# Two-block mixer and expert kernel: joints passed tile by tile, layer norm in fewer passes, gathers six ahead

### What does this kernel compute?

```python
def first_block(x, ...):
    for l in range(2):
        h = rms_norm(x, attn_norm[l])
        proj = h @ w_in[l]
        ...                      # mLSTM, latent attention, spatial gating -> y
        x = x + y @ w_out[l]
        x = x + hier_moe(rms_norm(x, ffn_norm[l]), ...)   # 32 experts, top-2 of 8 in one of 4 groups
    return x

def hybrid_layer(x, w_in, ..., w_out, ln_g, ln_b):        # second block, two of these
    proj = jnp.einsum("btd,de->bte", x, w_in)
    ...                          # gated delta rule, gated linear attention -> o
    y = jnp.einsum("bte,ed->btd", o, w_out)
    return layer_norm(DEEPNORM_ALPHA * x + y, ln_g, ln_b)

def layer_norm(x, g, b):
    mu = jnp.mean(x, -1, keepdims=True)
    var = jnp.mean(jnp.square(x - mu), -1, keepdims=True)
    return (x - mu) * lax.rsqrt(var + NORM_EPS) * g + b
```

### What does the change do?

At each joint one tile of x is transposed ahead of the projection in place of three, and each next tile is transposed whole between projection groups, with the additions, norms and copies ordered by tile as well. At the start the loads are issued in another order, and the first transpose waits for x and the constants alone. Between the layers of the second block the first tile's copies out of PSUM stand ahead of the last tile's layer norm. The layer norm takes the mean from sums that the residual instructions accumulate, subtracts it inside the instruction that multiplies by the gain, and squares x minus mean on ScalarE from x itself. The rows of the experts are gathered six blocks ahead into a ring of 6, and overflow blocks come in bit-reversed order (0, 8, 4, 12, 2, ...).

```diff
--- before.py
+++ after.py
@@ -51,14 +51,15 @@
 
 def block_order():
 
+    spread = sorted(range(NOVER), key=lambda j: f"{j:04b}"[::-1])
     order = list(range(6))
     over = 0
     for e in range(6, NE):
         order.append(e)
         if e % 2 and over < NOVER:
-            order.append(NE + over)
+            order.append(NE + spread[over])
             over += 1
-    return order + list(range(NE + over, NE + NOVER))
+    return order + [NE + j for j in spread[over:]]
 
 
 BLOCKS = block_order()
...
@@ -402,7 +404,7 @@
         krot = nat[:, :, MW + AW:MW + AW + 4 * ROPE].rearrange("p t (n f) -> p n t f", n=4)
         tq = nat[:, :, MW + AW + 4 * ROPE:MW + AW + 6 * ROPE].rearrange("p t (n f) -> p n t f", n=4)
         nat_flat = nat[:, :, :].rearrange("p t d -> p (t d)")
-        xg = nat_flat[:, 0:2048].rearrange("p (r d) -> p r d", r=4)
+        xg = [nat_flat[:, 512 * r:512 * (r + 1)] for r in (0, 1, 2, 3, 6, 7)]
         xgT = nat_flat[:, 2048:3072].rearrange("p (q c h j) -> p q c h j", q=2, c=4, h=2)
         yo = va[:, :, :, :].rearrange("p t h d -> p (t h d)").rearrange("p (r d) -> p r d", r=3)
         th, hid, hidT = (ebuf[:, :, :].rearrange("p a s -> p (a s)")[:, n * 256:(n + 1) * 256].rearrange(
@@ -443,11 +445,15 @@
 
             return ap.unsqueeze(1).to_broadcast([ap.shape[0], n, ap.shape[-1]])
 
+        over_at = [b for b in range(NB) if BLOCKS[b] >= NE]
+
         def brought(l, b):
 
-            mine = [c for c in range(NB) if slot_of(c) == slot_of(b) and (BLOCKS[c] < NE) == (BLOCKS[b] < NE)]
-            name = f"moe_w{slot_of(b)}" if BLOCKS[b] < NE else f"moe_over{slot_of(b)}"
-            return sg.sem(name), 16 * (len(mine) * l + mine.index(b) + 1)
+            if BLOCKS[b] >= NE:
+                p = over_at.index(b)
+                return sg.sem(f"moe_over{p % 3}"), 16 * (len(range(p % 3, NOVER, 3)) * l + p // 3 + 1)
+            mine = [c for c in range(NB) if slot_of(c) == slot_of(b) and BLOCKS[c] < NE]
+            return sg.sem(f"moe_w{slot_of(b)}"), 16 * (len(mine) * l + mine.index(b) + 1)
 
         def brought_down(l, b):
 
@@ -455,21 +461,26 @@
             return sg.sem(f"moe_v{slot_of(b)}"), 16 * (len(mine) * l + mine.index(b) + 1)
 
         def run_sync(sp, ahead):
-            for i in range(T):
+            def x_in(i):
+
                 sp.dma_start(x[:, i, :], A["x"][tok(i), :]).then_inc(sg.sem(f"y_in{i}"), 16)
-                if i == 0:
-                    sp.dma_start(cn[:, :], A["consts"][:, 0:4 * P]).then_inc(*did("const", 16))
+
+            x_in(0)
+            sp.dma_start(cn[:, :], A["consts"][:, 0:4 * P]).then_inc(sg.sem("y_in0"), 16)
+            x_in(1)
+            sp.dma_start(prms[:, :, :], A["pc"].rearrange("l p n -> p l n")).then_inc(*did("prm", 16))
+            sp.dma_start(ring[0][:, 0:KD * NA], A["w_a"][0]).then_inc(*did("w_in0", 16))
+            x_in(2)
+            x_in(3)
             sp.dma_start(cd[:, :], A["consts"][:, 4 * P:CN["lvl"]]).then_inc(*did("const", 16))
             sp.dma_start(posi[:, :], A["positions"]).then_inc(*did("const", 16))
-            sp.dma_start(prms[:, :, :], A["pc"].rearrange("l p n -> p l n")).then_inc(*did("prm", 16))
-            sp.dma_start(prbs[:, :, :], A["pb"].rearrange("l p n -> p l n")).then_inc(*did("prm", 16))
+            sp.dma_start(prbs[:, :, :], A["pb"].rearrange("l p n -> p l n")).then_inc(*did("const", 16))
             for l in range(L):
                 def load(n, src, width):
 
                     sp.dma_start(ring[n][:, 0:KD * width], src).then_inc(*did(f"w_in{n}", 16))
 
                 if l == 0:
-                    load(0, A["w_a"][0], NA)
                     load(1, A["w_384"][0, 0], MW)
                 load(2, A["w_384"][l, 1], MW)
                 sp.dma_start(w_uq[:, :, :], A["w_uq"][l].rearrange("(k p) n -> p k n", p=P)).then_inc(*did("w_small", 16))
...
@@ -762,13 +772,11 @@
                         pe.wait_ge(*after(l, "w_in2", 32))
                     rows_group(l, "c", 2, 2 * CW, i, i)
 
-                for i in range(3):
-                    x_tile(i)
-                a_group(0)
-                a_group(1)
-                x_tile(3)
-                a_group(2)
-                a_group(3)
+                x_tile(0)
+                for i in range(T):
+                    if i < T - 1:
+                        x_tile(i + 1)
+                    a_group(i)
                 q_chunk(l, 0)
                 for i in range(T):
                     pe.wait_ge(*emptied(l, "A", i))
...
@@ -1146,15 +1154,17 @@
                     act.activation(nat[:, i, :], x[:, i, :], ACT.Square, scale=1.0 / 32,
                                    accum_out=lnx[:, 3, i:i + 1]).then_inc(*did("ss_f"))
 
-                for i in range(3):
-                    x_squares(i)
-                act.wait_ge(*after(0, "prm", 32))
-                for i in range(3):
-                    halves(l, "xT", i, PC["attn"])
+                x_squares(0)
+                x_squares(1)
+                act.wait_ge(*after(0, "prm", 16))
+                halves(l, "xT", 0, PC["attn"])
+                x_squares(2)
+                halves(l, "xT", 1, PC["attn"])
                 x_squares(3)
+                a_rows(l, 0)
+                halves(l, "xT", 2, PC["attn"])
+                a_rows(l, 1)
                 halves(l, "xT", 3, PC["attn"])
-                a_rows(l, 0)
-                a_rows(l, 1)
                 if l == 0:
                     act.wait_ge(*after(0, "angles", 1))
                     act.activation(trig[:, 0, :, :], ang[:, 3, :, :], ACT.Sin)
@@ -1365,12 +1375,12 @@
 
                 def gather(b):
 
-                    if b >= 4:
-                        pool.wait_ge(sg.sem("moe_turned"), NB * l + b - 3)
+                    if b >= 6:
+                        pool.wait_ge(sg.sem("moe_turned"), NB * l + b - 5)
                     pool.indirect_dma_start(
-                        out=xg[:, b % 4, :], out_offset=None, in_=xn_rows,
+                        out=xg[b % 6], out_offset=None, in_=xn_rows,
                         in_offset=bass.IndirectOffsetOnAxis(ap=rows_ix[:, 0, BLOCKS[b]:BLOCKS[b] + 1], axis=0),
-                        bounds_check=2 * S - 1, oob_is_err=False).then_inc(sg.sem(f"moe_gathered{b % 4}"), 16)
+                        bounds_check=2 * S - 1, oob_is_err=False).then_inc(sg.sem(f"moe_gathered{b % 6}"), 16)
 
                 def over_weights(b):
 
@@ -1379,7 +1389,7 @@
                     pool.indirect_dma_start(
                         out=arena[:, slot_of(b) * WROW:(slot_of(b) + 1) * WROW], out_offset=None, in_=A["w123"],
                         in_offset=bass.IndirectOffsetOnAxis(ap=over_ix[:, j:j + 1], axis=0),
-                        bounds_check=L * NE * P - 1, oob_is_err=False).then_inc(sg.sem(f"moe_over{slot_of(b)}"), 16)
+                        bounds_check=L * NE * P - 1, oob_is_err=False).then_inc(sg.sem(f"moe_over{over_at.index(b) % 3}"), 16)
 
                 def scatter(b):
 
@@ -1390,12 +1400,12 @@
                         in_=yo[:, b % 3, :], in_offset=None, bounds_check=4 * S - 1,
                         oob_is_err=False).then_inc(sg.sem(f"moe_scattered{b % 3}"), 16)
 
-                for b in range(4):
+                for b in range(6):
                     gather(b)
                 pool.wait_ge(*after(l, "over_rows", 1))
                 for b in range(NB):
-                    if b + 4 < NB:
-                        gather(b + 4)
+                    if b + 6 < NB:
+                        gather(b + 6)
                     if b:
                         scatter(b - 1)
                     if b + 5 < NB and BLOCKS[b + 5] >= NE:
...
@@ -1777,17 +1787,14 @@
                     dve.wait_ge(*after(l, "ln_rs", i + 1))
                     ts(nat[:, i, :], x[:, i, :], lnx[:, 2, i:i + 1]).then_inc(*did("ln_done"))
 
-                for i in range(3):
-                    added(l, i)
-                    if i:
-                        xn(i - 1)
-                added(l, 3)
-                xn(2)
-                dve.wait_ge(*after(0, "prm", 32))
-                for i in range(3):
+                added(l, 0)
+                added(l, 1)
+                dve.wait_ge(*after(0, "prm", 16))
+                for i in range(T):
+                    xn(i)
                     halves(l, "xT", i, PC["attn"])
-                xn(3)
-                halves(l, "xT", 3, PC["attn"])
+                    if i < 2:
+                        added(l, i + 2)
                 if l == 0:
                     angles()
                 rank_norms(l)
...
@@ -2064,7 +2070,7 @@
         nat = sb("nat", [P, T, NATW2])
         ka = sb("ka", [P, 4, S])
         egl = sb("egl", [P, T, DH])
-        lns = sb("lns", [P, 4, T])
+        lns = sb("lns", [P, 6, T])
 
         ident, upper, low = cn[:, 0:P], cn[:, P:2 * P], cn[:, 3 * P:4 * P]
         tok = lambda t: slice(t * P, (t + 1) * P)
@@ -2376,12 +2382,11 @@
                 ins.then_inc(*full)
 
             for l in range(L):
```

(120 more changed lines are left out.)

### What does the profiler show before the change?

One profiled execution on the slowest core, in us unless ns is written; L12 is line 12 of the kernel. 1 busy time (PEld: TensorE's weight loads), 2 busy tenths in 40 slices (PEclk: granted clock), 3 DMA queues, 4 the chain that ended last, 5 costly groups with the idle time before them and its releaser, 6 DMA issues.

```text
span 2022.8 us, 24822 instructions
## 1 busy us (share of the span) xinstructions
PE 1901.1 (94%) x9590; PEld 1132.4 (56%) x9590; DVE 789.5 (39%) x1981; ACT 459.4 (23%) x1245; POOL 432.1 (21%) x463
## 2 busy tenths in 40 slices
PE   7999997999996999998888999699999989999997
PEld 4566555555553566555544555354668645466773
DVE  2735335211213553535311211223557242355644
ACT  3333210111112333221111111121322112223221
POOL 0101211334332010320333333000242000013300
PEclk9999897999997999988899999899999999999999
DMA  5121065999964022037799996212011021200201
GB/s 223 37 86 42 0 281 213 421 408 372 370 258 153 34 78 84 1 127 281 272 424 372 394 393 236 116 42 84 32 59 57 31 96 42 83 32 32 84 1 42
DMA packets 52821, 323.33 MB, mean 160 GB/s; under 512 B 20876, under 2 KB 22188, under 8 KB 29920
## 3 DMA queue, kind: packets, MB, share of 16 engines
q1 hardware_dynamic: 33344, 292.28, 36.6%
q0 software_dynamic: 19360, 29.45, 4.1%
HBM read 404.21 MB, written 30.93 MB: 215 GB/s over the span
## 4 chain that ended last, share of the span: by engine, by line
PE 87%; DVE 5%; DMA 4%; ACT 2%; issue 2%; POOL 1%; SPq 0%; POOLq 0%; DVEq 0%; ACTq 0%
PE bank L934 15%; PE bank L564 14%; PE bank L2201 10%; PE bank L2187 9%; PE bank L952 8%; PE bank L576 4%; PE bank L2375 3%; PE bank L2366 3%; PE bank L550 2%; DMA b_nat<-xn_rows,b_rows_ix 2%; PE bank L916 2%; PE bank L2172 2%; PE bank L922 1%; PE bank L651 1%; PE bank L638 1%
## 5 line engine op out<-in xcount | busy, mean ns | idle before, releaser
L934 PE MATMUL bank<-b_arena,b_nat 128*64 128x256 f32 x3008 | 345.3, 383 | 3.7 <-DVE b_nat L1414 3.7
L564 PE MATMUL bank<-b_arena 128*128 128x512 f32 (+2 forms) x768 | 307.9, 556 | 2.4 <-issue 2.2
L934 PEld LDWEIGHTS bank<-b_arena,b_nat 128*64 128x64 f32 x3008 | 219.2, 138 | 152.4 <-issue 59.7
L1414 DVE TENSOR_TENSOR b_nat<-bank,b_prm 128x512 f32<-128x512 f32 x94 | 65.1, 693 | 437.9 <-PE bank L916 437.8
L2201 PE MATMUL bank<-b_actT,b_ring 128*128 128x512 f32 x512 | 224.0, 595 | 0.0
L564 PEld LDWEIGHTS bank<-b_arena 128*128 128x128 f32 x768 | 145.2, 194 | 136.7 <-issue 106.8
L952 PE MATMUL bank<-b_arena,b_ebuf 128*64 128x512 f32 x752 | 184.1, 611 | 1.9 <-ACT b_ebuf L1255 1.9
L2187 PE MATMUL bank<-b_ring,b_actT 128*128 128x384 f32 (+1 forms) x512 | 176.2, 503 | 8.7 <-DVE b_actT L3078 8.7
L1387 POOL DMA_INDIRECT y_rows<-b_va,b_rows_ix x94 | 95.5, 1016 | 313.8 <-ACT b_va L1263 305.8
L2201 PEld LDWEIGHTS bank<-b_actT,b_ring 128*128 128x128 f32 x512 | 96.2, 190 | 114.8 <-issue 113.7
L2187 PEld LDWEIGHTS bank<-b_ring,b_actT 128*128 128x128 f32 x512 | 98.6, 196 | 79.2 <-issue 33.8
(11 more groups left out here) (368 smaller groups left out, 2458.7 us busy)
## 6 DMA issues: line engine op xcount, KB each, us to landing
b_arena<-in_w SPq DMA_DIRECT2D x64, 2048.0 KB, 11.4
b_arena<-in_w SPq DMA_DIRECT2D x64, 1024.0 KB, 9.1
b_ring<-in_w_t SPq DMA_DIRECT2D x8, 2048.0 KB, 8.6
b_arena<-in_w SPq DMA_DIRECT2D x8, 1536.0 KB, 8.9
b_ring<-in_w_n2b SPq DMA_DIRECT2D x6, 1536.0 KB, 7.0
b_arena<-in_w_out SPq DMA_DIRECT2D x4, 2048.0 KB, 7.4
b_arena<-y_rows SPq DMA_DIRECT2D x8, 1024.0 KB, 7.9
b_ring<-in_w_out SPq DMA_DIRECT2D x4, 2048.0 KB, 7.8
```

What stands on the lines that cost most here:

```text
L564: ins = pe.matmul(bank[:, 0:width], actT[:, k, tok(i)], w[:, k, :], start=k == 0, stop=k == KD - 1)
L934: ins = pe.matmul(psum[2 + b % 2][f * CAP:(f + 1) * CAP, 0:256], xgT[:, b % 2, k % 4, k // 4, :], w[:, k, f, :], start=k == 0, stop=k == K ...
L1414: return dve.tensor_tensor(out, a, b, op)
```

### How fast was the old version?

| | before |
|---|---|
| median of 3 runs | 2022.06 us (2019.47 to 2025.34) |
| profiled execution: its time, its span | 2024.57 us, 2022.8 us |
| TensorE matmuls busy | 1901.1 us (94%) |
| VectorE, ScalarE, GpSimd busy | 789.5, 459.4, 432.1 us |
| share of the chain that ended last | PE 87%, DVE 5%, DMA 4%, ACT 2%, issue 2%, POOL 1% |
| mean granted clock of TensorE | 0.961 of full speed |

### What was expected?

TensorE was taken to bound the kernel (busy 94% of the span, 87% of the chain), so gains come from its few waits: 5.5 + 1 + 5 + 7 + 2 + 3 + 9 = 32.5 us, about 1990 us, range 1979 to 2002.

### What happened to the run time?

New time over old: 0.9885, so faster.

The changed kernel took 2000.14 us (1998.16 to 2001.56), beside 2023.7 us for the kernel before: 0.9885 of its time, 95% interval 0.9865 to 0.9905. So it is faster by 23.6 us between the medians. The profiled execution has a span of 1998.2 us against 2022.8, so 24.6 us have to be found in the two traces.

A forecast was written before the change was run, and what follows sets the result against it.

The forecast's parts named there:

- the start: Kernel start: with one tile turned ahead and weights asked for earlier, the projection begins near 11 instead of 16.55 us; 5.5 us.
- the residuals' waits: Ahead of the second block's inside joint: the residuals' waits of 3.2 us mostly go; 2 us.
- the first block's joint: Joint inside the first block: second tile's norm stands behind the third residual, so most of the 15.0 us wait remains; 1 us.
- an estimate for the experts: Second mixture of experts: six gathers ahead give 12 us, scatters with three buffers give some back; 9 us taken.
- Where the blocks meet: Between the blocks: 11.7 us waited for x, projection behind the last tile's residual; now two tiles are enough; 5 us.
- Layer joint of the second block: Joint inside the second block: the 5.9 us wait for copies goes, with part of the slow-clock stretch (12.80 against 10.52); 7 us.
- End: Kernel end: loses the mean's reduction, the subtraction (0.76 us) and the last addition; 3 us.
- The forecast scatter waits: Second mixture of experts: scatters, with only three buffers, took 22.2 us to land against about 17 unstalled; give some back.
- The slower outcome, about 2030 us: Whole kernel: scatters take the gathers' place and stall more, earlier projections wait for weights, accumulating residuals run slow; chance 0.01.

### Why the prediction came out right, and where its terms failed

The forecast was 1990 us, within 1979 to 2002, and faster; the kernel took 2000.14 us. The direction was right and the time lay inside the range, near its upper edge. The forecast gain of 32.5 us was 9 us too large, and three of its terms failed: the start (5.5 us, none came), the residuals' waits (2 us, none came) and the first block's joint (1 us, none came). That they did not carry the time out of the range is owed to its width, to an estimate for the experts that had already been cut from 12 to 9 us, and to 3.2 us that nobody forecast.

**Main cause of the measured gain.** TensorE bounds the kernel (94% busy), and waits and slow stretches of it were taken out at four places, 23.0 us in all by the two traces. Where the blocks meet: 5.0 us. Layer joint of the second block: 7.6 us. Second expert stage: 7.2 us in the traces, 5.4 by medians. End: 3.2 us. A loss of 1.7 us up to the second expert stage and an unforecast 3.2 us make up the rest of the 24.6 us between the two spans; the medians are 23.6 us apart. Undoing parts showed it: with the second block's joints put back alone the kernel took 2008.21 us in place of 2000.14, with the expert stages put back alone 2005.49 us, and with the norm put back its end was 3.1 us longer in the trace (the medians, 1.7 us apart, do not resolve that).

**The start: 5.5 us forecast, 0.9 us lost.** This is the largest step that failed. It held that the projection could begin near 11 us, once one tile was turned ahead and the weights were asked for earlier. It began at 15.64 us. The reason lies in the change itself. Its program turns two tiles ahead of the first projection group, not one, so the second tile's norm holds the projection. And the third tile of x was now asked for behind 1.7 MB of weights and landed at 12.84 us, and both VectorE and ScalarE waited for it ahead of the second tile's norm. With that wait moved behind the second tile, the projection began at 13.95 us. Even so it did not come near 11: the first tile's norm could not start before the parameters had landed (at 7.56 us in that run), and the second tile's transposes still stood ahead.

The rest of the lead went in slow instructions. 8 transposes took 1.97 us, against 0.87 later, and the first 16 projection matmuls 6.84 us, against 5.70 for the next 16. Before, 24 transposes in a row (5.38 us) had run ahead of the projection, and its first 32 matmuls took 11.63 us, nearly 2 x 5.70. Why they were slow is not shown. 1.97 us is what 8 transposes also took where the granted clock was 0.50 of full (1.2 GHz, 640 to 650 us in the kernel before), but at the start the profile gives a granted clock of 1.00, as it does there even for the idle stretch before the first transpose (a nearly idle stretch later, 630 to 640 us, reads 0.50), so it cannot decide. What the runs show is that after a start with holes the first 16 matmuls took 6.16 to 7.75 us in six traces of the same start code, and the first chunk behind the projection began at 40.2 to 42.5 us, against 40.4 before: between nothing and 2.0 us lost.

**First block's layer joint: 1 us forecast, 0.5 us lost.** The reason given for a small gain was right: the second tile's norm stands behind the third residual, and the wait of 15.0 us stayed at 15.0. What was missed is that one more tile is turned inside the projection (0.87 us) and the first 16 matmuls took 7.71 us. The half microsecond itself is not shown as a loss: from the first expert group of layer 0 to the first chunk of the next layer it took 338.6 us before, 339.1 after, and 336.8 to 339.2 in other kernels with the same joint.

**Where the blocks meet: 5 us forecast, 5.0 measured.** The projection no longer stood behind the last tile's residual. With the old order put back, it again began only after that residual's copy, and the stretch took 31.8 us in place of 26.1. The size is right to 2 us at best: with the same new order the stretch took 24.2 to 26.1 us in the traces of six kernels, against 31.1 before.

**Second block's layer joint: 7 us forecast, 7.6 measured.** The 7.6 us are the wait of 5.9 us and 1.7 us of the slow stretch behind it: the first 32 matmuls took 11.15 us in place of 12.80. The forecast had set the 12.80 against 10.52 us, but those were matmuls of 384 columns and these have 408, so what could be won there was less than it took it for. The new order does it alone: with it and the long norm no wait remained, and the joint took as long as with both parts. With the old order and the short norm, 2.8 us of the 5.9 us wait remained. So either part takes out at least half of the wait, and together they give no more than the order by itself.

**Residual waits in the output projection: 2 us forecast, 0 measured.** They stood at 3.2 us before, after, and with the old norm. They are two waits of 1.6 us, one in the output projection of each layer, so only one of them stood ahead of the joint, and no shortening of the norm touched either.

**End: 3 us forecast, 3.2 measured.** The reduction (1.23 us), the subtraction (0.76 us) and the last addition (1.23 us) left the chain; with the old norm put back they returned, and the end was 3.1 us longer.

**Expert stage: 9 us forecast, 7.2 in the traces, 5.4 by the medians.** The mechanism was right. Gathers behind overflow loads in one queue came up to 7.8 us late, and two more buffers ended that: with six gathers and plain order the kernel took 2000.51 us, as with both parts, and with four gathers and plain order 2005.49 us. The spread order with four gathers took 2002.53 us, and in its one trace the stage was as short as with both parts (301.9 us, TensorE waiting at most 4.0 us for a gather), so whether the spread alone would have done is open. The forecast scatter waits came too. ScalarE waited 72.1 us for scatters where it had waited for none, but its slack kept most of that from TensorE (2.7 us against 1.0). What was not forecast is that the overflow weights themselves then come last: a load of 25.0 us, 5.2 us of waiting. Before, no wait for weights stood in the trace: the gather issued right behind such a load was waited for first. It took 32.5 us to land; between 1130 and 1150 us, with no overflow weights to move, a gather took 4.4 us. The Trainium skill, page "DMA: Bandwidth & Descriptors", section "Two DMAs through the same engine are not ordered", says that within one queue of one DMA engine descriptors start in order; the trace agrees with it in these two times.

**Unforecast: 3.2 us from code that nobody touched.** Twice, 1.6 us were gained at the gate columns of the second block. That stretch took 25.9 us in 8, 24.2 in 7 and 22.6 in 1 of its 16 passes in the eight traces, with one and the same code, and in five of the traces the two layers differ, so nothing shows that the change brought it; how much of the 23.6 us between the medians is such chance is open.

**The slower outcome, about 2030 us,** did not come near: scatters did come late, but no projection waited for its weights, and the accumulating residual took 0.71 us against 0.70.

### What carries over to other kernels?

A joint gains from tile-by-tile passing only where every engine's own order lets the second tile through: look along each engine's program for a wait on a later tile, and on the load order behind it. When several kinds of transfer share a queue with a rare large one, list them all with their leads (buffers times block time) before deepening one ring; here the leads were, by estimates from blocks of 6.0 us, 24 us for the gathers (four buffers) and 18 us for the scatters (three), and some 21 us for the overflow weights (25.0 us to land, 4.3 us of them waited for), all under the 25 to 32 us that loads and gathers took. Two changes that shorten the same wait do not add, so undo each alone before giving either the whole gain. And count in the program how many tiles stand ahead of the first group: a loop that turns tile i + 1 before group i has turned two.

### What did the runs show of the hardware that was not expected?

One stretch of 100 matmuls and transposes of the second block, the gate columns with the projection groups on either side, took 25.9 us in 8 of the 16 passes that the eight traces hold, 24.2 in 7 and 22.6 us once, with the same code in all kernels. In the two chains below the code is the same (first the changed kernel, layer 0; then the one with the old joints, layer 1):

```profile
1480.88 3.46 PE bank L2218 x32
1484.34 2.40 PE bank L2178 x16
```

```profile
1840.03 4.61 PE bank L2217 x32
1844.64 3.62 PE bank L2177 x16
```

The first line of each is 32 matmuls of one column, the second 16 transposes. The granted clock fell there from 1.00 (2.4 GHz) to a mean of 0.71 over 1490 to 1500 us in the kernel before, and to 0.83 over 1480 to 1490 us after; the transposes then took 2.40 or 3.62 us. How late the clock comes back differs from layer to layer of one run, which makes 1.6 us of noise at each such place.

At the very start the length varied too: the first 16 matmuls of the projection took 6.16 to 7.75 us in six traces with the same code up to there. The Trainium skill, page "TensorE: Matmul & The Clock Gate", Part 1, says that the number of slow matmuls at a kernel's start varies between runs of one kernel; these times agree. The slow stretch at the gate columns, in mid-kernel, is shown by its rows alone.

Overflow weights (3.1 MB) took 25.0 us while the other weight loads ran. The scatters between 1060 and 1185 us took 17.0 us in the median and the gathers 20.0 (up to 25.2 and 29.4), against 7.2 and 11.3 from 1185 us on, all in the changed kernel. The load of the DMA engines alone does not do that: in the kernel before, between 1130 and 1150 us, they were 99% busy with other weights and no overflow weights moved, and scatters took 8.5 us and gathers 4.4. One large transfer in the software queue delays small ones for several blocks.
